# GpSimd's 2048-column products cut into quarters, and a new order table, in a two-layer hybrid decoder on eight cores

## The chip, the cores and the metric

The kernel runs on all eight NeuronCores of one Trainium2 chip. Each core has its own TensorE (PE), VectorE (DVE), ScalarE (ACT), GpSimd (POOL) and SyncE (SP, which here only issues DMAs), and sixteen DMA engines. The cores do not talk to each other: each takes one prompt of the batch and sixteen of the decode sequences. The metric is the device time of the slowest core, in microseconds (us).

## The reference

One step of a two-layer recurrent decoder. Layer 0 runs Mamba-2 SSD heads and Griffin RG-LRU blocks side by side, layer 1 runs GLA and HGRN2 heads side by side; each layer ends in a layer norm, a squared-ReLU MLP and another layer norm.

```python
for layer in range(DEPTH):                      # DEPTH = 2
    if layer % 2 == 0: mixed, ... = _even_mixer(h, ...)   # SSD + RG-LRU
    else:              mixed, ... = _odd_mixer(h, ...)    # GLA + HGRN2
    h = _layer_norm(ALPHA * h + mixed, ...)
    h = _layer_norm(ALPHA * h + _sq_relu_mlp(h, w1, w2), ...)

# every recurrence, per chunk, for a decode sequence with a state s that comes from outside:
o = einsum('bthk,bhkv->bthv', q_c, s)
s = s * exp(bl_c)[..., None] + einsum('bshk,bshv->bhkv', k_c, v_c)
```

`D_MODEL` is 1024, `D_FF` 4096, the prompt has 2048 + 16 tokens, and a core has 16 decode sequences of 8 tokens with their own states. The product `s * exp(bl_c)` of these sixteen states is what the first part of the change is about.

## The kernel before

The tokens of a core are cut into five tiles: four of 512 columns and a short one of 144 (the last 16 of the prompt and the 128 decode tokens). A tile goes through layer 0 as pass 0 to 4 and through layer 1 as pass 5 to 9 (`p` in the code), so passes 4 and 9 are the short ones. Activations lie with features on the 128 partitions and tokens on the columns. A pass has a mixer (input projections `cv`, `z`, `rg1.g` or `c0a`, `c0b`; then the recurrences), an output projection `op` (eight items of 16 matmuls), a layer norm (`lsm`, `lnAm`, `lnBm`), and the MLP: 32 items `p1` of 8 matmuls (hidden features, `bank<-hbm_s,wf_s`) and 16 items `p2` of 16 matmuls (`bank<-hid_s,wf_s`), then the second norm (`lsf`, `lnAf`, `lnBf`). The mixer of pass p+1 does not need the MLP of pass p within a layer, only the carried recurrent states, so the two may be laid side by side.

Weights are float32 in HBM. During the first passes GpSimd's queue issues 126 DMAs `wc` (`wbf<-wts`) that convert 1 MB pieces to bfloat16 in HBM, and SP's queue loads a converted piece of 0.5 MB (`wm`, `wf`) into a ring of five or four buffers each time that it is used.

Every engine has one instruction stream, and its order is written out by hand as a table of words, `ORDER` (lines 205 to 594): a word `kind.i.part` is one item, and the n-th time that it stands there it means the n-th pass. `BANKS` gives each item of PE its PSUM bank, in the same order. Each item waits on semaphores for what it needs, and as an engine runs its items in order, an item that waits holds back all that stand behind it.

In the short pass of each layer, GpSimd's items `sv` (pass 4, eight of them) and `su` (pass 9, sixteen) multiply a state of 128 x 2048 float32 by its decays, and `bm` (pass 4, two) and `km` (pass 9, twelve) spread a 128 x 128 block over the sixteen sequences under a mask, also 128 x 2048. The convolution `cv` on VectorE (`conv`, tile name `xc` or `xr`) is four multiply-adds in a row for each of 20 channels.

Constants `cb_s` (identity, masks, selectors in bfloat16) come in by the item `lc` on GpSimd's queue; the first tile's activations `hbx_s` by `hx`, the gate weights `wax_s` by `lw`.

Of the kernel before, what the change touches and what calls it, by code (L numbers as in the profile page):

```python
# [210 lines left out]
rg1.0.i0 rg1.0.r0 rg1.1.g1 rg1.0.r1 gn.1 rg1.0.i1 cv.15 rg1.1.i0 rg1.1.r0 rg1.2.g0 cv.16 rg1.2.g1 cv.17 rg1.1.r1 rg1.1.i1 rg1.2.r0 rg1.2.i0 rg1.3.g0
cv.18 rg1.2.r1 rg1.2.i1 cv.19 rg1.3.g1 rg1.3.i0 rg1.3.r0 rg1.3.r1 rg1.3.i1 op.0 op.1 op.2 op.3 lsm.1.x lsm.0 lsm.1.s lsm.2 lsm.3.s lsm.3.x op.4 lsm.4
dt.0 s2.0.e s2.1.e s2.2.e s2.3.e s1.0.g0 s1.0.g1 s2.4.e dt2.0.t dt2.0.e s2.5.e op.5 lsm.5.s lsm.5.x op.6 lsm.6 op.7 lsm.7.s lsm.7.x s2.6.e cv.0 cv.1
s2.7.e cv.2 cv.3 bt.0 bt.1 cv.4 cb.0 cb.1 s1.1.g1 cv.5 s1.0.x s2.0.u cv.6 s3.0.i s1.1.x s1.1.g0 s3.0.y cv.7 s2.1.u s1.2.g0 cv.8 s3.1.i s1.2.g1 s3.1.y
# [2526 lines left out]
```

## Time and profile before

| what | value |
|---|---|
| runs, median (range) | 2782.21 us (2780.43 to 2782.24) |
| profiled execution, its own time | 2781.02 us |
| its span, slowest core (core 5) | 2778.9 us |
| spans of the eight cores | 2764.9 to 2778.9 us |
| busy share PE, DVE, ACT, POOL | 85%, 66%, 59%, 28% |

The time of the profiled execution is its span and 2.1 us around it. Busy shares are means over stages that differ much; the table by stage is the more useful view. A busy PE is not a PE at its peak, since a matmul counts as busy for longer at the low clock.

### The profile page before, as it was taken

Reading aid. Unit: us, or ns where it says so; the run is one execution under the profiler, and the core shown is the slowest. Engines: PE = TensorE matmul, PEld = TensorE weight load, DVE = VectorE, ACT = ScalarE, POOL = GpSimd, SP = SyncE. Lnnn points to the kernel's source line nnn. Section 1 sums busy time; section 2 is a strip of 40 time slices with the busy share of each in tenths; the row PEclk is TensorE's granted clock in tenths of the full one; section 3 lists DMA queues with packets and bytes.
Section 4 is the critical chain, followed back from the end, with each engine's and each line's share of the span. In section 5 each row is a group of like instructions: output and inputs, shape, how many; then the busy total and the mean of one; then the engine's idle time right before and its main releaser. Section 6 shows DMA issues by size and latency. Waiting matters only on the chain.

```text
span 2778.9 us, 51153 instructions; the slowest of 8 cores (2764.9 to 2778.9 us)
## 1 busy us (share of the span) xinstructions
PE 2367.0 (85%) x14844; PEld 1238.4 (45%) x14844; DVE 1828.7 (66%) x3323; ACT 1653.2 (59%) x2931; POOL 783.0 (28%) x896
## 2 busy tenths in 40 slices
PE   3754686998988998958899889999999999978985
PEld 1421242444433453434456645545554555444555
DVE  3785687467664898685777746655676565756673
ACT  2464348444563658532778847865787476856553
POOL 2244134312153225442322210212021110225550
PEclk8877798999999999969999999999999999989998
DMA  9999987888799896666876844353645443668887
GB/s 149 170 141 174 151 138 144 171 170 154 182 217 191 175 202 172 195 168 188 253 184 202 254 144 150 116 167 123 189 131 152 140 132 116 217 216 271 303 289 251
DMA packets 123421, 503.78 MB, mean 181 GB/s; under 512 B 13824, under 2 KB 14352, under 8 KB 113936
## 3 DMA queue, kind: packets, MB, share of 16 engines
q1 hardware_dynamic: 101808, 420.04, 50.4%
q0 software_dynamic: 21344, 80.48, 21.7%
q8 instruction: 129, 2.11, 0.3%
q14 instruction: 140, 1.15, 0.2%
HBM read 535.64 MB, written 111.35 MB: 233 GB/s over the span
## 4 chain that ended last, share of the span: by engine, by line
PE 54%; DVE 16%; DMA 9%; issue 9%; ACT 9%; POOL 2%; DVEq 1%; another core or an unknown queue 0%; ACTq 0%; SPq 0%; POOLq 0%
PE bank L1162 54%; DVE xc L1933 4%; DMA wf_s<-wbf 3%; DMA wm_s<-wbf 3%; ACT L1507 2%; DMA hbx_s<-hsp 2%; DVE xc L1930 1%; DVE h L1933 1%; DVE Sx L1933 1%; DMA wbf<-wts 1%; DVE h L1925 1%; DVE bp L1936 1%; DVEq L708 1%; ACT dec L1509 1%; DVE gs L1933 1%
## 5 line engine op out<-in xcount | busy, mean ns | idle before, releaser
L1162 PE MATMUL bank<-hbx_s,wm_s 128*128 128x512 bf16 (+1 forms) x3040 | 640.0, 362 | 38.7 <-DMA wm_s<-wbf 25.2
L1162 PE MATMUL bank<-hbm_s,wf_s 128*128 128x512 bf16 (+1 forms) x2560 | 512.1, 355 | 28.5 <-DMA wf_s<-wbf 16.2
L1162 PE MATMUL bank<-hid_s,wf_s 128*128 128x512 bf16 (+1 forms) x2560 | 507.8, 353 | 19.0 <-DMA wf_s<-wbf 6.5
L1162 PEld LDWEIGHTS bank<-hbx_s,wm_s 128*128 128x128 bf16 x3040 | 280.8, 101 | 328.1 <-issue 88.7
L1507 ACT ACT_TABLE_LOAD x284 | 364.4, 1283 | 84.9 <-PE bank L1162 35.5
L1162 PEld LDWEIGHTS bank<-hbm_s,wf_s 128*128 128x128 bf16 x2560 | 235.4, 100 | 269.7 <-issue 49.2
L1162 PEld LDWEIGHTS bank<-hid_s,wf_s 128*128 128x128 bf16 x2560 | 232.0, 99 | 259.4 <-issue 39.7
L1162 PE MATMUL bank<-yT_s,wm_s 128*128 128x512 bf16 (+1 forms) x1280 | 249.5, 355 | 35.6 <-POOL yT_s L2346 32.2
L1509 ACT ACTIVATE rl<-bank 128x512 f32<-128x512 f32 (+1 forms) x320 | 168.2, 531 | 187.8 <-PE bank L1162 180.4
L1933 DVE SCALAR_TENSOR_TENSOR h<-h,bank 128x512 f32<-128x512 f32 (+1 forms) x160 | 97.0, 607 | 223.0 <-PE bank L1162 222.3
L1925 DVE TENSOR_TENSOR hid_s<-bank,rl 128x512 bf16<-128x512 f32 (+1 forms) x256 | 148.1, 590 | 134.1 <-ACT rl L1509 126.9
L1933 DVE SCALAR_TENSOR_TENSOR xc<-u,pcol_s,xc 128x512 f32<-128x512 f32 (+2 forms) x288 | 193.1, 671 | 30.9 <-DVE xc L1933 0.7
L1162 PEld LDWEIGHTS bank<-yT_s,wm_s 128*128 128x128 bf16 x1280 | 117.4, 99 | 164.1 <-issue 48.7
L1162 PE MATMUL bank<-wm_s,hbx_s 128*128 128x128 bf16 (+3 forms) x1728 | 142.1, 239 | 3.5 <-DVE hid_s L1925 1.1
L1509 ACT ACTIVATE lnqm<-h 128x512 bf16<-128x512 f32 (+1 forms) x80 | 44.0, 566 | 166.6 <-DVE h L1933 99.3
L2515 POOL CAST ktb<-kf 128x512 bf16<-128x512 f32 (+1 forms) x60 | 37.7, 628 | 337.1 <-DVE kf L1925 293.1
L1162 PEld LDWEIGHTS bank<-wm_s,hbx_s 128*128 128x128 bf16 (+1 forms) x1728 | 122.1, 98 | 19.6 <-issue 7.0
L2509 POOL TENSOR_SCALAR kf<-kf,dcol_s 128x512 f32<-128x512 f32 (+1 forms) x40 | 50.3, 1257 | 250.1 <-ACT lf L1509 249.9
L2346 POOL TENSOR_TENSOR lnxm<-h 128x512 bf16<-128x512 f32 (+1 forms) x40 | 45.9, 1150 | 263.6 <-DVE h L1933 238.3
L2346 POOL TENSOR_TENSOR lnxf<-h 128x512 bf16<-128x512 f32 (+1 forms) x40 | 49.6, 1242 | 173.5 <-DVE h L1933 167.6
L2346 POOL TENSOR_TENSOR kte<-kf,E 128x512 bf16<-128x512 f32 (+1 forms) x72 | 64.1, 897 | 113.5 <-DVE kf L1925 52.8
L1936 DVE TENSOR_TENSOR_SCAN bp<-cm_s,lf 128x512 f32<-128x512 f32 (+1 forms) x60 | 67.3, 1122 | 36.0 <-ACT lf L1509 33.0
(268 smaller groups left out, 4025.5 us busy)
## 6 DMA issues: line engine op xcount, KB each, us to landing
wf_s<-wbf SPq DMA_DIRECT2D x320, 512.0 KB, 5.3
wm_s<-wbf SPq DMA_DIRECT2D x310, 512.0 KB, 6.8
wbf<-wts POOLq DMA_DIRECT2D x126, 512.0 KB, 13.2
h<-hin SPq DMA_DIRECT2D x4, 2048.0 KB, 21.9
hsp<-h SPq DMA_DIRECT2D x4, 2048.0 KB, 9.8
...
```

Source lines behind the costliest of these rows:

```text
L708: self.e.wait_ge(sem, v)
L1162: return e.matmul(out, lhsT=lhsT, rhs=rhs, start=start, stop=stop)
L1507: e.preload_act_table_set(TABLES[want])
L1509: return e.activation(out=out, in_=in_, func=func, **kw)
L1925: return e.tensor_tensor(out=out, in0=a, in1=b, op=op)
L1930: return e.tensor_scalar(out=out, in0=a, scalar1=s1, scalar2=s2, op0=op0, op1=op1)
L1933: return e.scalar_tensor_tensor(out=out, in0=a, scalar=s, in1=b, op0=op0, op1=op1)
L1936: return e.tensor_tensor_scan(out=out, data0=d0, data1=d1, initial=init, op0=ALU.mult, op1=ALU.add)
L2346: return e.tensor_tensor(out=out, in0=a, in1=b, op=op)
L2509: e.tensor_scalar(out=kf, in0=kf, scalar1=dc("noml", i - 4), scalar2=dc("oml", i - 4), op0=ALU.mult, op1=ALU.add).then_inc(me, 1)
L2515: e.tensor_copy(out=V["ktb"][:, :], in_=V["kf"][:, :]).then_inc(me, 1)
```

## The change

In `pool_program`, each product of 2048 columns is issued as four instructions of 512 columns; the semaphore is raised by the last of them, so nobody is released sooner than by a whole product. And the whole of `ORDER` and `BANKS` is replaced by other numbers. The items are the same; only their places differ.

```diff
--- before.py
+++ after.py
@@ ORDER, PE's first line (one of some 390 lines that are replaced) @@
-dt.0 dt2.0.t dt2.0.e cv.0 cv.1 cv.2 cv.3 z.0 cv.4 cb.0 cb.1 z.1 cv.5 s1.0.x bt.0 s1.0.g0 s1.1.g0 s1.0.g1 s2.0.u s1.1.g1 s1.2.g1 s1.3.g1 z.2 s2.0.e
...
@@ pool_program @@
                     o = seqs(V["Sn"][i % 2][:, :])
-                    tt(o, o, V["eblS"][:, 0:16].unsqueeze(2).broadcast_to([128, 16, 128]), ALU.mult).then_inc(me, 1)
+                    for q in range(0, 16, 4):
+                        mul = tt(o[:, q:q + 4, :], o[:, q:q + 4, :], V["eblS"][:, q:q + 4].unsqueeze(2).broadcast_to([128, 4, 128]), ALU.mult)
+                    mul.then_inc(me, 1)
                 elif kind == "su":
...
                     c = 1 + (8 * (i % 2) if u < 4 else 0)
-                    tt(o, o, V["eb"][u % 2][:, c:c + m].unsqueeze(2).broadcast_to([128, m, 2048 // m]), ALU.mult).then_inc(me, 1)
+                    for q in range(0, m, m // 4):
+                        scale = V["eb"][u % 2][:, c + q:c + q + m // 4].unsqueeze(2).broadcast_to([128, m // 4, 2048 // m])
+                        mul = tt(o[:, q:q + m // 4, :], o[:, q:q + m // 4, :], scale, ALU.mult)
+                    mul.then_inc(me, 1)
                 elif kind == "bm":
...
-                    tt(seqs(V["Bm"][:, :]), V["Btok"][i][:, 128:256].unsqueeze(1).broadcast_to([128, 16, 128]),
-                       seqm.unsqueeze(2).broadcast_to([128, 16, 128]), ALU.mult).then_inc(me, 1)
+                    for q in range(0, 16, 4):
+                        mul = tt(seqs(V["Bm"][:, :])[:, q:q + 4, :], V["Btok"][i][:, 128:256].unsqueeze(1).broadcast_to([128, 4, 128]),
+                                 seqm[:, q:q + 4].unsqueeze(2).broadcast_to([128, 4, 128]), ALU.mult)
+                    mul.then_inc(me, 1)
...
```

`km` is changed as `bm` is.

**GpSimd's queue at the start.** The rows are GpSimd's instructions and DMA issues in program order. Before:

```order
L2368 DMA wdt_s<-wdt 128x640
L2369 MEMSET tail 128x60
L2373 DMA wax_s<-rg_w 128x2048
L2401 DMA hbx_s<-hin 128x4096
L2379 DMA wbf<-wts 128x2048 x8
L2371 DMA cb_s<-cbits 128x1952
```

And now:

```order
L2368 DMA wdt_s<-wdt 128x640
L2369 MEMSET tail 128x60
L2401 DMA hbx_s<-hin 128x4096
L2371 DMA cb_s<-cbits 128x1952
L2373 DMA wax_s<-rg_w 128x2048
L2379 DMA wbf<-wts 128x2048 x8
```

The activations and the constants now go ahead of the gate weights and of the first eight conversions.

**PE in the mixer of pass 1, where the MLP of pass 0 begins.** `bank<-hbm_s,wf_s` is the first MLP product (8 matmuls an item), `MT,wax_s` the gates of the RG-LRU at the mixer's end, `xc`, `xdte`, `Sb` and `MT,xdp` the SSD heads in its first half. Before, the first MLP rows stand among the last gates:

```order
L1162 MATMUL bank<-yT_s,cb_s 128x512 x4
L1162 MATMUL bank<-MT_0_119,wax_s 128x512 x2
L1162 MATMUL bank<-MT_0_120,wax_s 128x512 x2
L1162 MATMUL bank<-hbx_s,wm_s 128x512 x8
L1162 MATMUL bank<-hbm_s,wf_s 128x512 x16
L1162 MATMUL bank<-hbx_s,wm_s 128x512 x8
L1162 MATMUL bank<-MT_0_119,wax_s 128x512 x2
```

Now they stand among the SSD heads:

```order
L1233 MATMUL bank<-cm_s,xc_0_103 128x128 x4
L1162 MATMUL bank<-hbx_s,wm_s 128x512 x8
L1162 MATMUL bank<-xdte_0_109,Btok_0_97 128x128 x4
L1162 MATMUL bank<-bsp_88,cb_s 128x512
L1162 MATMUL bank<-CT_0_95,Sb_122 128x128 x4
L1233 MATMUL bank<-cm_s,xc_0_104 128x128 x4
L1162 MATMUL bank<-hbm_s,wf_s 128x512 x8
L1162 MATMUL bank<-xdte_0_110,Btok_0_97 128x128 x4
```

Between the first output projection of pass 0 and that of pass 1, PE had 16 items `p1` of pass 0 and now has 28 `p1` and 8 `p2`. Between those of pass 1 and pass 2 it had 48 `p1` and 28 `p2`, and now has 36 and 22. In each later stage the two tables differ by at most 3 items of the MLP.

**GpSimd at the first state products of pass 4.** `Bm` is the item `bm.0`, `eblS` marks `sv.0` and `sv.1`. Before:

```order
L2355 COPY tailo_176<-u_4_146 128x48
L2346 TENSOR_TENSOR Bm_183<-Btok_4_142,cb_s 128x2048
L2346 TENSOR_TENSOR h_0_61<-h_0_61,eblS_178 128x2048
L2346 TENSOR_TENSOR Sn_4_182<-Sn_4_182,eblS_178 128x2048
L2426 COPY u_4_147<-tail 128x3
```

And now:

```order
L2346 TENSOR_TENSOR lnxm_71<-h_1_62 128x512
L2346 TENSOR_TENSOR h_0_61<-h_0_61,eblS_178 128x512 x4
L2346 TENSOR_TENSOR lnxm_72<-h_1_62 128x512
L2346 TENSOR_TENSOR Sn_4_182<-Sn_4_182,eblS_178 128x512 x4
L2354 COPY tailo_176<-u_4_146 128x3
```

The three products no longer stand in a row, and each state product is four rows of 512 columns. In the same pass, PE's first item of the MLP of pass 3 stood behind the SSD items of the fourth head pair and now stands ahead of the first. On ScalarE the new order needs 296 table loads where there were 284.

## Rows read from the trace of the kernel before

**Rows 1.** The page: busy time by engine, then the stretches' PE clock and DMA.

```profile
PE 2367.0 (85%) x14844; PEld 1238.4 (45%) x14844; DVE 1828.7 (66%) x3323; ACT 1653.2 (59%) x2931; POOL 783.0 (28%) x896
...
PEclk8877798999999999969999999999999999989998
DMA  9999987888799896666876844353645443668887
```

**Rows 2.** Windows, cut where each pass's first output projection starts.

```profile
core 5: us, PE busy (x) PEld busy (x) DVE busy (x) ACT busy (x) POOL busy (x), PEclk, DMA share, GB/s
0.00:246.00 246.00, 122.39 (x606) 59.00 (x606) 164.87 (x280) 119.67 (x186) 93.58 (x132) 0.79 0.99 158
246.00:513.00 267.00, 191.03 (x884) 85.13 (x885) 180.00 (x300) 143.66 (x226) 94.09 (x124) 0.85 0.88 149
513.00:865.00 352.00, 321.89 (x1593) 149.13 (x1592) 221.10 (x365) 172.66 (x286) 99.67 (x125) 0.96 0.87 180
...
1139.00:1403.00 264.00, 212.53 (x1305) 107.45 (x1303) 184.02 (x463) 127.52 (x308) 90.50 (x146) 0.86 0.73 208
...
1880.00:2158.00 278.00, 269.39 (x1683) 141.85 (x1682) 178.43 (x297) 195.52 (x323) 47.91 (x41) 1.00 0.49 150
...
2435.00:2685.00 250.00, 221.30 (x1696) 121.46 (x1694) 169.08 (x299) 154.51 (x293) 123.15 (x78) 0.94 0.84 273
2685.00:2779.00 94.00, 58.99 (x712) 48.50 (x710) 40.78 (x114) 31.15 (x90) 9.91 (x11) 0.89 0.76 256
```

**Rows 3.** Timeline of PE: start, length, instruction, in brackets the idle time before.

```profile
21.38 3.37 PE L1162 MATMUL bank<-hbx_s,wdt_s 128*80 128x512 bf16 x8 [21.38 <-DMA hbx_s<-hin]
...
45.98 3.61 PE L1162 MATMUL bank<-hbx_s,wm_s 128*128 128x512 bf16 x16 [0.33 <-DMA wm_s<-wbf]
...
72.46 1.09 PE L1233 MATMUL bank<-cm_s,xc 128*128 128x128 f32 x4 [8.09 <-DMA cb_s<-cbits]
```

**Rows 4.** The chain that ended last, from 765 to 860 us: start, length.

```profile
769.80 12.61 DMA wm_s<-wbf
...
795.01 19.91 DMA wm_s<-wbf
...
833.43 25.69 DMA wf_s<-wbf
```

**Rows 5.** Timelines of GpSimd and of VectorE, in pass 4.

```profile
1179.39 3.74 POOL L2346 TENSOR_TENSOR Bm<-Btok,cb_s 128x2048 bf16<-128x2048 bf16 x1 [1.18 <-ACT Btok L1509]
1183.09 3.60 POOL L2346 TENSOR_TENSOR h<-h,eblS 128x2048 f32<-128x2048 f32 x1
1187.17 3.61 POOL L2346 TENSOR_TENSOR Sn<-Sn,eblS 128x2048 f32<-128x2048 f32 x1 [0.48 <-ACT eblS L1509]
...
1180.40 2.76 DVE L1930 TENSOR_SCALAR xc<-u,pcol_s 128x16 f32<-128x16 f32 x1
1183.28 7.54 DVE L1933 SCALAR_TENSOR_TENSOR xc<-u,pcol_s,xc 128x16 f32<-128x16 f32 x3
...
1342.43 3.43 DVE L1925 TENSOR_TENSOR tmp<-CB,sT 128x16 f32<-128x16 f32 x1 [0.17 <-DVE rg_bsp L1925]
```

**Rows 6.** The tile xc on VectorE, duration min/median/max in ns: passes 0 to 3, then pass 4.

```profile
L1933 DVE SCALAR_TENSOR_TENSOR xc<-u,pcol_s,xc x192: 750/751/1720, 44.4 to 1083.9; 128x512 f32<-128x512 f32 x192
...
L1933 DVE SCALAR_TENSOR_TENSOR xc<-u,pcol_s,xc x90: 233/350/3910, 1183.3 to 1370.4; 128x16 f32<-128x16 f32 x45, 128x128 f32<-128x128 f32 x45
```

**Rows 7.** Timeline of VectorE in pass 9, and the tile kf there (ns).

```profile
2471.12 2.80 DVE L1925 TENSOR_TENSOR h<-h,lnmeanm 128x512 f32<-128x512 f32 x1 [1.21 <-ACT lnmeanm L1509]
...
2670.58 3.71 DVE L1925 TENSOR_TENSOR kf<-kf,E 128x144 f32<-128x144 f32 x1
...
L1925 DVE TENSOR_TENSOR kf<-kf,E x12: 290/1514/3705, 2465.9 to 2670.6; 128x144 f32<-128x144 f32 x12
```

**Rows 8.** GpSimd's groups by shape: busy us, mean ns, idle before them.

```profile
L2346 POOL TENSOR_TENSOR Y<-ebs,xc 128x512 f32<-128x512 f32 x32 | 44.2, 1383 | 101.9 <-DVE ebs L1933 62.1 <-DVE xc L1933 29.9 <-DVE yT_s L1933 10.0
L2346 POOL TENSOR_TENSOR km<-ktok,cb_s 128x2048 bf16<-128x2048 bf16 x12 | 43.4, 3621 | 24.8 <-PE bank L1162 21.9 <-ACT ktok L1512 2.9
...
L2346 POOL TENSOR_TENSOR Y<-ebs,xc 128x144 f32<-128x144 f32 x8 | 4.3, 533 | 31.9 <-DVE xc L1933 31.8
```

**Rows 9.** Windows inside pass 4, columns as in rows 2.

```profile
1180.00:1192.00 12.00, 2.87 (x33) 2.63 (x30) 11.44 (x8) 3.16 (x6) 10.30 (x3) 0.70 0.63 195
1192.00:1250.00 58.00, 37.44 (x286) 20.05 (x284) 45.80 (x142) 21.42 (x75) 18.57 (x46) 0.62 0.64 164
```

**Rows 10.** ScalarE's table loads, from the page's groups.

```profile
L1507 ACT ACT_TABLE_LOAD x284 | 364.4, 1283 | 84.9 <-PE bank L1162 35.5
```

More of the change, by code:

```diff
@@ L211 @@
[L211 to L214, printed above, removed]
@@ new lines @@
+p1.31 c3.7 c0a.7.q c0a.8.q c0a.9.q c0a.9.k c2.7.s c0b.8.v0 c0b.9.g0 c0b.9.v0 c0b.10.g0 c2.8.s c4.7 c2.8.k p2.8 c5.7 c0b.11.g0 c2.9.s c0a.10.k c3.8
+c2.9.k p2.9 lsf.0 c0a.10.q c4.8 c3.9 p2.10 lsf.1.s c0b.10.v0 c4.9 c5.8 p2.11 lsf.1.x c5.9 lsf.2 c0a.11.k c2.10.k c2.10.s p2.12 lsf.3.x lsf.3.s
+c0a.11.q c0b.11.v0 lsf.4 c3.10 p2.13 p2.14 p2.15 lsf.5.x lsf.5.s lsf.6 c4.10 c2.11.s c2.11.k lr.0 lsf.7.s lsf.7.x c3.11 c5.10 c4.11 c5.11 op.0
+c0a.0.gk op.1 op.2 op.3 op.4 op.5 c0a.1.gk op.6 c0a.0.k c0b.0.v0 c2.0.k c0a.0.q op.7 c3.0.u lsm.1.x lsm.3.x c0a.2.gk c0a.3.gk lsm.0 lsm.1.s su.0.a
@@ new lines @@
+c2.4 c4.3.q0 c0a.5.s c4.3.q c0a.5.l c0b.5.v c3.4.b0 p1.2 c1.5.l p1.3.r c5.3 c3.4.b1 c3.4.b2 c3.4.b c1.5.e2 c1.5.e1 c0a.6.t p1.4 p1.5.r p1.6 c4.4
+c3.5.b0 c0b.6.v c0a.6.s c2.5 c5.4 p1.7.r p1.8 p1.9.r c0a.6.l c3.5.b1 p1.10 c3.5.b2 c3.5.b p1.11.r c1.6.l c1.6.e2 p1.12 c4.5 p1.13.r c1.6.e1 p1.14
+c3.6.b0 c0b.4.t0 c2.6 c0b.5.t0 c3.6.b1 c3.6.b2 c3.6.b c0a.7.s c0a.7.l c5.5 c0a.7.t p1.15.r c1.7.e2 c1.7.e1 c1.7.l c0b.7.v c4.6 c0b.6.t0 c0a.8.s
+c0a.8.t c0a.8.l c2.7 c5.6 c0b.8.v c1.8.l c3.7.b0 c1.8.e2 c0a.9.t c3.7.b1 c3.7.b2 c1.8.e1 c3.7.b c0b.7.t0 c0a.9.s c4.7 c2.8 c0a.9.l c0b.9.v c5.7
@@ new lines @@
+p2.13 c3.10 p2.14 p2.15 c2.11 c3.11 lnAf.0 c5.10 lnBf.0.d lnBf.1.d lnBf.0.m lnBf.1.m lnBf.2.d c5.11 lnBf.2.m lnBf.3.d lnBf.4.d lnBf.3.m lnBf.4.m
+lnBf.5.d op.0 lnBf.5.m c1.0.scan lnBf.6.d lnBf.7.d c1.0.l lnBf.6.m op.1 lnBf.7.m op.2 op.3 op.4 op.5 c1.1.scan op.6 c1.0.k c1.0.q op.7 su.0.a
+c1.2.scan su.0.b c2.0 c1.1.q c1.1.k c1.1.l su.0.c lnBm.0.d lnAm.0 su.0.d su.1.a su.1.b c1.3.scan c1.2.q c1.2.k lnBm.0.m c2.1 su.1.c su.1.d c2.2
+lnBm.1.d c0b.0.g0 lnBm.1.m lnBm.2.d c0b.0.g1 lnBm.2.m c0b.1.g0 lnBm.3.d lnBm.4.d c0b.1.g1 lnBm.3.m lnBm.4.m lnBm.5.d lnBm.6.d lnBm.5.m lnBm.6.m
@@ L523 @@
+p2.1 p2.2 p2.3 p2.4 p2.5 p2.6 p2.7 p1.16 p1.17.s p1.18 p1.19.s p1.20 p1.21.s p1.22 p1.23.s p1.24 p1.25.s p1.26 p1.27.s p1.28 p1.29.s p1.30 p1.31.s
+p2.8 p2.9 p2.10 p2.11 p2.12 p2.13 p2.14 p2.15 lnBf.0.d lnAf.0 lnBf.1.d lnBf.2.d lnBf.3.d lnBf.4.d lnBf.0.m lnBf.1.m lnBf.2.m lnBf.3.m lnBf.4.m
+lnBf.5.d lnBf.6.d lnBf.5.m lnBf.6.m lnBf.7.d lnBf.7.m
 """,
     "pool": """
[L525 removed]
@@ L2494, in pool_program @@
                         w.wait_ge(*at("pe_su", p, state_units(i - 1)[-1], "d"))
-                    tt(seqs(V["km"][:, :]), V["ktok"][:, 128:256].unsqueeze(1).broadcast_to([128, 16, 128]),
-                       seqm.unsqueeze(2).broadcast_to([128, 16, 128]), ALU.mult).then_inc(me, 1)
+                    for q in range(0, 16, 4):
+                        mul = tt(seqs(V["km"][:, :])[:, q:q + 4, :], V["ktok"][:, 128:256].unsqueeze(1).broadcast_to([128, 4, 128]),
+                                 seqm[:, q:q + 4].unsqueeze(2).broadcast_to([128, 4, 128]), ALU.mult)
+                    mul.then_inc(me, 1)
                 elif kind in ("lsm", "lsf"):
```

736 lines of the change are left out of this document (363 added, 373 removed), and 30 rows, old and new, of the table BANKS.

## The prediction

> **What bounds the kernel now.** I read the page first, for whether one engine bounds it. PE is busy 2367 of 2779 us and idle 412; the stretches of low clock and of a nearly full DMA share lie together at the start, and one low stretch stands alone in the middle [rows 1]. So the middle and the end are close to PE's own speed, and the losses must be looked for by stage. The windows, cut where each pass's output projection begins, give them [rows 2]: PE idles 124 us before 246 us, 76 in the mixer of pass 1 (246 to 513), 30 in the next stage, 51 in the mixer of the short pass 4 (1139 to 1403), 29 in that of pass 9 (2435 to 2685) and 35 at the end. A full pass of layer 1 idles 9 of 278 us at clock 1.00: there is nothing to win in such a stage. No engine is full in the lossy ones: in 246 to 513 VectorE works 180 of 267 us, PE 191 at clock 0.85, ScalarE 144, and the DMA engines 0.88. That stage is a chain of latencies with no other work laid beside it, and near the limit of the DMA engines. In pass 4 the clock falls to 0.62 for 58 us in which PE is busy 37 [rows 9]. There the timelines show why VectorE is late [rows 5]: one of its instructions on 16 columns takes 2.8 us, three more 7.5 us, each ending as a 2048-column product of GpSimd ends. The median of these instructions in pass 4 is 350 ns [rows 6].
>
> **The products in quarters.** In pass 4 seven VectorE instructions are stretched so, to 2.8 to 3.9 us, 24.1 us together; the first and the last stand in [rows 5]. Their own length is about 0.25 us each, so 22 us are waiting. In pass 9 there are fifteen of 1.8 to 3.7 us, 42.8 us together, first and last in [rows 7], where the short form of the same instruction takes 0.29; 38 us are waiting. What a quarter would still cost is bounded by the full passes, where GpSimd's ops have 512 columns: the longest of 192 instructions on xc there took 1.72 us against 0.75 undisturbed [rows 6], so at most 1.0 us a time. If each of the 22 is still held 0.7 us on average, the waiting falls from 60 to 15 us: 17 us of VectorE's time saved in pass 4 and 28 in pass 9. Not all of it is on the path. In 1180 to 1192 it is: PE is busy 2.9 of 12 us [rows 9]. I take 12 of the 17. In pass 9 PE is busy 221 of 250 [rows 2], so most of the waiting is covered by the MLP of pass 8; I take 10 of the 28. Bounds for both together: 0 and 45.
>
> The Trainium skill says the same of these waits (SBUF — State Buffer, "Who interferes with whom"): VectorE instructions with two SBUF inputs and GpSimd's share a port pair, which whoever starts first holds for the whole instruction. The rule works both ways, and this speaks against the change: VectorE may now step in between the quarters and lengthen the product. By the rule alone both effects are to be expected, and the sum would keep the 22 us less the third rival's price below.
>
> GpSimd itself pays. From 144 to 512 columns its addition on Y goes from 533 to 1383 ns [rows 8]: 2.3 ns a column and a fixed 0.2 us. Three more fixed parts for each of 38 products are 0.6 us a product, 23 us. At the other end, a quarter costs as much as a 512-column addition, 1.38 us, so 5.5 us for 3.6 [rows 8], 1.9 us a product and 72 us in all. GpSimd is busy 91 of 264 us in pass 4's stage and 123 of 250 in pass 9's [rows 2], so nothing queues for long. But a product's own users (the state updates on VectorE, then the stores and next loads on SP's queue) get it 0.6 to 1.9 us later. I take 3 us on the path for that; bounds 0 and 15.
>
> **The start.** PE waits 8.1 us for `cb_s`, until 72.5 us, since its load stands behind eight conversions [rows 3]. It now goes ahead of them. In exchange every conversion starts later by one transfer, so the first weights come some 5 us later than the 39 us of before; what is left is 8.1 - 5 = 3 us. Bounds -5 and 8.
>
> **MLP work laid beside the mixer of pass 1.** The order moves 12 items of 8 matmuls and 8 items of 16 out of the stage after 513 us into that of 246 to 513: 224 matmuls. Sixteen take 3.61 us back to back at the full clock [rows 3], with 0.14 of it the tail of the last one, so 0.217 us each and 48.6 us together. PE has 76 us idle there [rows 2] to take them. The stage after loses that work less what comes back into it from the stages behind (2 items of 16): 42 us. It is 352 us long with PE busy 322, VectorE 221, so PE sets its length and 42 us come off, if the DMAs follow. Do they? The full passes of layer 1 move about 73 weight pieces and three transfers of activations in 278 us at a share of 0.49 [rows 2]: 136 us, about 1.7 us a piece. The moved items bring 15 pieces more before the projection of pass 1, 25 us of DMA time, on 0.88 of 267 = 235 us (and the stage before is at 0.99). 260 of 267 is 0.97. At such a share the chain shows what a late piece costs: 12.6, 19.9 and 25.7 us between 769 and 860 us [rows 4]. I take it that the stage of pass 1 becomes 15 us longer, so 27 us are left. Bounds: -46 (second rival) and 42.
>
> **Pass 4's order.** Eight items of pass 3's MLP (64 matmuls, 14 us) now stand ahead of the third head pair, where PE had 21 us idle and ran at half the full clock for most of the rest [rows 9]; the three products in a row are pulled apart. The first product's chain is the same otherwise. I take 6 us beyond the above; bounds -10 and 20.
>
> **The rest.** Twelve more table loads of 1.28 us are 15 us of ScalarE [rows 10], which is busy 1653 of 2779; spread over ten passes and behind PE, nothing; without that cover 15 us. The banks follow the new order, and a bank that is freed late would stop PE for a microsecond or two at a time; I see no side. For layer 1's full passes the two orders have the same PE work by stage, and PE idles 9 us in each: 0, bounds -15 and 10.
>
> **The sum** against the profiled execution, 2781.0 us: 12 + 10 - 3 + 3 + 27 + 6 = 55 us, so 2726. The runs' median is 1.2 us higher, 2727. The terms were each read where they are largest, and savings that overlap (the clock, the same idle time in pass 4 counted under two edits) are worth less together: I give 5 us back and say 2732.
>
> **The rivals.**
> - Only the quarters work (chance 0.17). The DMA engines are so full until 513 us that what PE does earlier is paid by late pieces, and 27 becomes 0. For it: shares of 0.99 and 0.88 [rows 2]. Against: three fewer conversions fall between the two projections. 2732 + 27 = 2759.
> - The weights hold back the mixer, and the kernel is slower (0.11). PE's and SP's queues are in order; a `wf` piece that comes late now stands in front of the SSD heads of pass 1, which before had no MLP piece among them. If seven of the fifteen more pieces are late by the 12.6 us of the mildest late one [rows 4], that is 88 us against the 42 that come off later: -46 where I had 27. 2732 + 73 = 2805. It decides from six such pieces on: 76 us late turn my 55 of gain into a loss.
> - The quarters bring nothing (0.14). VectorE takes the port between the quarters, at up to 0.75 us an instruction [rows 6] three times a product: 2.3 us on each of 38, and the state chain of pass 9 (28 products, 63 us on 123 of 250) becomes the bound as often as the waits did. Against: the longest wait on both sides is then under 2 us. 12 and 10 become 0: 2732 + 22 = 2754.
> - The gains cancel against stalls that the new order makes elsewhere, within 0.2% (0.06): 2782.
>
> **How the numbers follow.** My forecast, both parts at work, has 0.52: 2732, its own range 2705 to 2750. The first and third rivals lie below 2776 and are faster too. A measurement of this kernel tells about 0.2%, 5.6 us, from no change. Faster: 0.52 + 0.17 + 0.14 = 0.83; the same 0.06; slower 0.11. The range takes in the forecast's bounds and the two milder rivals: 2698 to 2776.
>
> **What would show it.** In the changed kernel's profile: no VectorE instruction of 16 or 144 columns over 2 us in passes 4 and 9, and GpSimd's quarters at 0.95 to 1.4 us; no wait for `cb_s` at PE; PE idle under 45 us in the stage of pass 1's mixer, whose length stays within 267 + 25, and the next stage 305 to 320 us; the low clock near 1200 us shorter; full layer 1 passes at 265 to 278 us. I am wrong if PE waits for `wf_s` for tens of microseconds before 513, if the first conversions' delay moves the whole start by more than 5 us, or if the layer 1 passes lose their even pace.

## The result, and the profile after

The changed kernel takes 2748.0 us in the median (2744.6 to 2757.1, 4 runs), the kernel before 2782.2: a ratio of 0.9875, with a 95% interval of 0.9841 to 0.9909. I had said 2732. The profiled execution took 2745.6 us. Where one half of the cores (0 to 3, or 4 to 7) ran at a lower clock I read the other half, and for four experiments (the new first two stages, the banks kept, the banks alone, the start alone) I give the longest of cores 0 to 3 beside the ratio, since cores 4 to 7 of the kernel before were some 20 us slower in that session.

"Item" and "unit" mean the same below: one word of `ORDER`, for the MLP 8 or 16 matmuls.

This is the page of the changed kernel, for [rows 1] and [rows 10]. PE has 11 us less busy time, VectorE 41 less, GpSimd 23 more; there are twelve more table loads, as the order said.

```profile
PE 2356.2 (86%) x14844; PEld 1243.3 (45%) x14844; DVE 1788.2 (65%) x3323; ACT 1666.2 (61%) x2943; POOL 805.5 (29%) x1010
...
L1507 ACT ACT_TABLE_LOAD x296 | 379.8, 1283 | 87.4 <-PE bank L1162 50.0
```

The windows, cut where each pass's output projection begins, with the columns of [rows 2]:

```profile
core 3: us, PE busy (x) PEld busy (x) DVE busy (x) ACT busy (x) POOL busy (x), PEclk, DMA share, GB/s
0.00:251.00 251.00, 127.54 (x606) 58.79 (x606) 163.98 (x280) 125.61 (x190) 95.33 (x135) 0.78 0.99 158
251.00:527.00 276.00, 222.45 (x1102) 104.55 (x1103) 189.21 (x312) 153.73 (x243) 95.13 (x121) 0.90 0.95 169
527.00:832.00 305.00, 278.15 (x1408) 130.90 (x1407) 209.67 (x346) 170.87 (x277) 100.47 (x123) 0.96 0.84 177
832.00:1126.00 294.00, 253.61 (x1316) 120.94 (x1315) 221.83 (x364) 180.29 (x288) 96.75 (x119) 0.95 0.81 180
1126.00:1368.00 242.00, 203.54 (x1281) 103.45 (x1280) 157.06 (x445) 112.59 (x289) 88.83 (x174) 0.89 0.74 217
...
2102.00:2392.00 290.00, 275.37 (x1710) 145.01 (x1708) 181.22 (x299) 200.44 (x328) 48.98 (x43) 0.99 0.45 145
2392.00:2652.00 260.00, 235.58 (x1731) 130.03 (x1729) 139.06 (x290) 150.79 (x290) 134.07 (x158) 0.92 0.81 269
```

Two rows of the kernel before (core 5) that [rows 2] leaves out, the stages of pass 3 and pass 8:

```profile
865.00:1139.00 274.00, 256.53 (x1344) 122.05 (x1342) 208.03 (x340) 169.33 (x272) 96.17 (x114) 0.99 0.79 180
...
2158.00:2435.00 277.00, 270.05 (x1696) 143.18 (x1695) 173.26 (x285) 186.95 (x313) 44.69 (x43) 1.00 0.47 150
```

Set the lengths against these and [rows 2]: the first stage is 5 us longer (251 for 246), that of pass 1 9 us longer, the next 47 shorter, and the stage of pass 4 22 shorter. The stage of pass 3 grew from 274 to 294 us, the stage of pass 8 by 13 and that of pass 9 by 10: none of these three losses was in my sum. In pass 9 VectorE's busy time fell from 169 to 139 us, as forecast, and the stage is longer all the same.

VectorE's waits behind the products are down to about the length of one quarter. These are the tiles xc in pass 4 and kf in pass 9 again, duration min/median/max in ns, for [rows 6] and [rows 7]: 1.12 and 1.09 us at most, where 3.91 and 3.71 stood.

```profile
L1933 DVE SCALAR_TENSOR_TENSOR xc<-u,pcol_s,xc x96: 233/350/1123, 1158.4 to 1340.9; 128x16 f32<-128x16 f32 x48, 128x128 f32<-128x128 f32 x48
...
L1925 DVE TENSOR_TENSOR kf<-kf,E x12: 295/302/1091, 2418.7 to 2640.4; 128x144 f32<-128x144 f32 x12
```

And GpSimd's quarters, in the groups by shape (for [rows 8]): 1.05 to 1.07 us each, so 4.2 to 4.3 a product for 3.6.

```profile
L2346 POOL TENSOR_TENSOR Sn<-Sn,eblS 128x512 f32<-128x512 f32 x16 | 16.3, 1048 | 2.3 <-ACT eblS L1509 1.8 <-DMA Sn<-st_ssd 0.6
...
L2346 POOL TENSOR_TENSOR km<-ktok,cb_s 128x512 bf16<-128x512 bf16 x44 | 45.7, 1070 | 24.7 <-PE bank L1162 23.5 <-ACT ktok L1512 1.2
```

What PE waits for in the stage of pass 0 of the changed kernel, which grew: us in total, times, longest.

```profile
PE bank L1162 <- DMA hbx_s<-hin: 17.2, 1, 17.2
...
PE bank L1162 <- ACT ebs L1509: 11.4, 2, 6.9
...
PE bank L1162 <- DVE nbsp L1929: 8.8, 1, 8.8
```

The wait for `cb_s` [rows 3] is not there. In the stage of pass 3 one wait of 17.7 us for the last columns of `yT_s`, the tile that the output projection reads, is new. VectorE's timeline shows what comes before it (start, length), then PE's:

```profile
1113.67 6.30 DVE L1933 SCALAR_TENSOR_TENSOR h<-h,pcol_s,lnrstdf 128x512 f32<-128x512 f32 x8
...
1120.68 1.28 DVE L1936 TENSOR_TENSOR_SCAN ebs<-dec,hcar,rg_xdte 128x512 f32<-128x512 f32 x1
...
1123.52 6.43 PE L1162 MATMUL bank<-yT_s,wm_s 128*128 128x512 bf16 x16 [17.69 <-POOL yT_s L2346]
```

The eight instructions on `h` are the norm behind the MLP of pass 2 (`lnBf`); the scan behind them belongs to pass 3's last recurrence, and its result goes through GpSimd into `yT_s`. In the old order VectorE does this norm only after that recurrence, under the output projection. So the new order takes work of pass 4's stage into that of pass 3, ahead of what PE needs.

### The profile page after: what moved, and what is told of

The parts are those of the page before. It is cut to its first block, busy times and chain, and to the rows that moved or that the text cites. A ratio compares the mean times of both kernels' runs of the same rounds, so it can differ in the third digit from the quotient of the medians.

```text
span 2744.0 us, 51334 instructions; the slowest of 8 cores (2716.7 to 2744.0 us)
## 1 busy us (share of the span) xinstructions
PE 2356.2 (86%) x14844; PEld 1243.3 (45%) x14844; DVE 1788.2 (65%) x3323; ACT 1666.2 (61%) x2943; POOL 805.5 (29%) x1010
## 4 chain that ended last, share of the span: by engine, by line
PE 54%; DMA 12%; DVE 11%; ACT 10%; issue 9%; POOL 2%; another core or an unknown queue 1%; DVEq 0%; ACTq 0%; SPq 0%; POOLq 0%
PE bank L1162 53%; DMA wm_s<-wbf 4%; DMA wf_s<-wbf 3%; ACT L1507 3%; DMA wbf<-wts 3%; DVE xc L1933 2%; DVE h L1933 1%; DMA h<-st_gh 1%; DVE h L1925 1%; DVE bp L1936 1%; DVE xc L1930 1%; ACT CB L1509 1%; DMA gh_s<-Sng 1%; ACT rl L1509 1%
## 5 line engine op out<-in xcount | busy, mean ns | idle before, releaser
L1162 PE MATMUL bank<-hbm_s,wf_s 128*128 128x512 bf16 (+1 forms) x2560 | 519.5, 357 | 21.4 <-DMA wf_s<-wbf 9.8
L1162 PE MATMUL bank<-hid_s,wf_s 128*128 128x512 bf16 (+1 forms) x2560 | 502.1, 351 | 13.4 <-DMA wf_s<-wbf 12.1
L1162 PE MATMUL bank<-yT_s,wm_s 128*128 128x512 bf16 (+1 forms) x1280 | 256.0, 360 | 61.5 <-POOL yT_s L2346 54.1
L1933 DVE SCALAR_TENSOR_TENSOR xc<-u,pcol_s,xc 128x512 f32<-128x512 f32 (+2 forms) x288 | 185.4, 644 | 30.7 <-DVE xc L1933 0.5
L1162 PEld LDWEIGHTS bank<-wm_s,hbx_s 128*128 128x128 bf16 (+1 forms) x1728 | 124.0, 99 | 30.7 <-issue 15.6
L2518 POOL TENSOR_SCALAR kf<-kf,dcol_s 128x512 f32<-128x512 f32 (+1 forms) x40 | 59.2, 1480 | 205.9 <-ACT lf L1509 205.8
L1930 DVE TENSOR_SCALAR xc<-u,pcol_s 128x512 f32<-128x512 f32 (+1 forms) x96 | 64.2, 669 | 52.1 <-POOL Y L2346 27.5
## 6 DMA issues: line engine op xcount, KB each, us to landing
wbf<-wts POOLq DMA_DIRECT2D x126, 512.0 KB, 15.7
h<-hsp SPq DMA_DIRECT2D x4, 2048.0 KB, 11.3
```

Of the source, the lines that this page charges most:

```text
L1162: return e.matmul(out, lhsT=lhsT, rhs=rhs, start=start, stop=stop)
L1930: return e.tensor_scalar(out=out, in0=a, scalar1=s1, scalar2=s2, op0=op0, op1=op1)
L1933: return e.scalar_tensor_tensor(out=out, in0=a, scalar=s, in1=b, op0=op0, op1=op1)
L2518: e.tensor_scalar(out=kf, in0=kf, scalar1=dc("noml", i - 4), scalar2=dc("oml", i - 4), op0=ALU.mult, op1=ALU.add).then_inc(me, 1)
```

## The experiments

Stage lengths below are medians over the eight cores of the profiled execution, cut where the first unit of each pass's output projection ends, so that they can be compared within 1 to 3 us; "end" runs to the core's last instruction. "New" and "old" are the orders of the changed kernel and of the one before.

| kernel | 0 | 1 | 2 | 3 | 4 | 5+6 | 7 | 8 | 9 | end |
|---|---|---|---|---|---|---|---|---|---|---|
| before | 251 | 266 | 351 | 274 | 261 | 475 | 273 | 277 | 252 | 92 |
| changed | 256 | 272 | 301 | 292 | 240 | 463 | 273 | 290 | 257 | 88 |
| quarters alone | 250 | 266 | 348 | 274 | 259 | 473 | 273 | 277 | 253 | 92 |
| order alone | 253 | 270 | 299 | 289 | 243 | 463 | 273 | 291 | 258 | 87 |
| new to pass 2 | 252 | 270 | 299 | 280 | 259 | 473 | 273 | 278 | 252 | 92 |
| products cut | 250 | 266 | 347 | 274 | 251 | 474 | 273 | 276 | 248 | 92 |
| new then old, banks kept | 253 | 270 | 298 | 289 | 241 | 469 | 273 | 278 | 252 | 93 |

**The quarters alone.**

```diff
 elif kind == "sv":
-    tt(o, o, V["eblS"][:, 0:16].unsqueeze(2)..., ALU.mult).then_inc(me, 1)
+    for q in range(0, 16, 4):
+        mul = tt(o[:, q:q + 4, :], o[:, q:q + 4, :], V["eblS"][:, q:q + 4].unsqueeze(2)..., ALU.mult)
+    mul.then_inc(me, 1)
```

(and so in su, bm and km; both tables of the kernel before)

> The old order with GpSimd's products of 2048 columns in quarters, nothing else. My account of the gain (the interleave of stages 0 to 2 and, for less, the quarters): the quarters shorten the stage of pass 4 by 5 to 15 us and that of pass 9 by 0 to 10 us, so 2760 to 2775 us. The rival that the quarters bring all of the gain: 2748. The rival that they bring nothing, because what waits behind the lock is not on the path: 2782 to 2785 us. In every case no VectorE instruction of these two passes lasts over 2 us.

Measured: a ratio of 1.0001 to the kernel before (0.9992 to 1.0010). The quarters alone bring nothing clear of the noise, where I had said 2760 to 2775 us. The windows of passes 4 and 9 show where it went; the reader is to compare them with the rows of [rows 2] for the same stages:

```profile
core 4: us, PE busy (x) PEld busy (x) DVE busy (x) ACT busy (x) POOL busy (x), PEclk, DMA share, GB/s
1140.00:1398.00 258.00, 206.03 (x1271) 106.33 (x1293) 174.54 (x454) 127.38 (x308) 95.36 (x176) 0.87 0.69 211
2422.00:2674.00 252.00, 218.76 (x1624) 121.34 (x1648) 142.55 (x292) 152.32 (x289) 130.40 (x154) 0.92 0.78 262
```

VectorE gives up 27 us in pass 9 and the stage keeps its length. VectorE was busy 169 of 250 us there before, and PE 221 [rows 2]: shorter waits on VectorE turned into idle time of VectorE. One of VectorE's instructions in pass 4 lasted 4.3 us all the same (last section).

**The order alone.**

```diff
-    for q in range(0, 16, 4):
-        mul = tt(o[:, q:q + 4, :], o[:, q:q + 4, :], V["eblS"][:, q:q + 4].unsqueeze(2)..., ALU.mult)
-    mul.then_inc(me, 1)
+    tt(o, o, V["eblS"][:, 0:16].unsqueeze(2)..., ALU.mult).then_inc(me, 1)
```

(the changed kernel with whole products, as before)

> The changed kernel's order with each product of 2048 columns in one instruction, as before. My account: stages 0 to 3 as in the changed kernel (-13 us against the kernel before), pass 4 loses the 5 to 15 us that the quarters gave, so 2755 to 2770 us. If the quarters bring nothing: 2748. If this order leans on them (it was laid out for quarters): over 2775.

Measured: 2744.9 us, 0.9889 (0.9869 to 0.9910). The order has all of the gain that can be told from noise. Pass 4's stage is 243 us with whole products and 240 with quarters, and 261 and 259 with the old order: 2 to 3 us is what they give there, about as much as the stages can be compared to. My account named the right stages for the gain and put 10 to 20 us too much on the quarters.

**The new order to pass 2, the old one behind it.** On PE, around the seam:

```diff
-... lsf.1.s lsf.2 lsf.3.x lsf.3.s dt.0 p2.12 p2.13 op.0 op.1 dt2.0.t dt2.0.e op.2    (new)
+... lsf.1.s lsf.2 dt.0 op.0 op.1 op.2 lsf.3.x op.3 op.4 lsf.3.s dt2.0.t              (new until op.0 of pass 2, then old)
```

> The new order up to the output projection of the third full pass (the first 832 us), the old order behind it, quarters throughout. My account: this holds the whole gain of the interleave (+5, +9 and -47 us in its three stages, together -33) and drops the stage of pass 3 that grew by 20 us; with the quarters of pass 4 some -10: 2735 to 2745 us. The rival that the gain of the long third stage is only borrowed from the fourth (more MLP work done early, none left to fill it) gives the 20 us back there also in the old order: 2755 to 2765 us.

Measured: 2739.6 us, 0.9870 (0.9845 to 0.9894); the changed kernel's ratio is 0.9875. The first three stages keep their gain: 821 us against 864 with the old order. The forecast time is met, but not by the stages it was made of: pass 3's falls from 292 to 280, and pass 4's rises from 240 to 259. Stages 3 and 4 together take 539 us here, 532 in the changed kernel and 535 before. The loss of 18 to 20 us in the stage of pass 3 and the gain of 21 in that of pass 4 are one shift across the cut, worth 3 us.

**Mixed stages.** As above, but the old order for the stage of pass 3 only, the new one from there to the projection of pass 7, and the old one for the rest.

```diff
-... lsf.7.s lsf.7.x rg1.3.g0 dt.0 op.0 dt2.0.t s2.0.e op.1 op.2 lsm.1.x op.3             (pass 3, new)
+... lsf.5.x lsf.5.s p2.15 lsf.6 lsf.7.s lsf.7.x op.0 dt2.0.t s2.0.e op.1 op.2 lsm.1.x    (pass 3, old and then new)
```

> The new order up to the third full pass's output projection, the old one for the stage behind it (pass 3), the new one from there to the output projection of pass 7, the old one for the last two stages; quarters throughout. If the losses of the new order belong to the order inside these stages (+20 in the stage of pass 3, +13 and +10 in the last two) this is 2748 - 43 = 2705 us, and I take 2700 to 2720. If the losses are paid for gains elsewhere (work carried over from one stage to the next), it is 2740 to 2755 us.

Measured: 0.9900 (0.9880 to 0.9921), some 2751 us. The time is in the second range (2740 to 2755), but neither account had the reason. The last two stages have the old order's lengths (278 and 251 us), so the losses there do belong to the order inside them. The stage of pass 3 took 301 us and pass 4's 248, 549 together, 14 to 17 more than either order through both, and the stage of pass 7, ahead of the second seam, 280 for 273. PE has the same items up to pass 3's projection as in the kernel before this one, but VectorE has the norm of pass 2 ahead of the last recurrences, as in the changed kernel; PE on core 0 waits 22 us for it, and not at all in the kernel before this one:

```profile
1118.93 5.25 PE L1158 MATMUL bank<-yT_s,wm_s 128*128 128x512 bf16 x16 [22.13 <-POOL yT_s L2342]
```

**The products on the states cut to a quarter.** This kernel works out only the first quarter of the columns of the 24 products.

```diff
-                    for q in range(0, 16, 4):
+                    for q in (0,):
...
-                    for q in range(0, m, m // 4):
+                    for q in (0,):
```

> The old order; of the 24 products on the carried states, 8 in pass 4 and 16 in pass 9, only the first quarter of the columns is worked out (the other three are left out, so these states and what follows from them are not the reference's). GpSimd loses some 75 us of work and VectorE the waits behind it. If the lock and the time of these products are on no path, as the quarters suggest, it is at most 5 us under 2779, so 2774 to 2780. If they are on the path but the quarters lost on their own length what they freed, it is 2755 to 2768 us.

Measured: 2768.2 us, 0.9979 (0.9960 to 0.9998), between the two ranges (2774 to 2780, and 2755 to 2768) and at the edge of the second; against the quarters alone 14 us less by the stages and 0.2% in the runs. Windows of passes 4 and 9 on core 1, columns as above: GpSimd lost 26 and 44 us, the stages 8 and 5 us (259 to 251, 253 to 248).

```profile
1137.00:1389.00 252.00, 207.17 (x1305) 105.75 (x1305) 170.96 (x462) 127.09 (x308) 69.48 (x152) 0.88 0.72 220
2413.00:2662.00 249.00, 220.30 (x1677) 120.73 (x1678) 139.95 (x296) 155.40 (x294) 86.58 (x111) 0.94 0.80 273
```

So the length of these products bounds little: taking away three quarters of the work gives 6 to 14 us. I had credited shorter waits on them with 22.

**The MLP let into the gaps, old order of the mixers.** On PE, pass 1, from s1.3.g1 to s2.4.u:

```diff
-s1.3.g1 z.1 s1.3.x s3.2.y s2.3.u cv.9 s3.3.i s1.4.g1 z.2 z.3 s1.5.g1 s1.4.g0 s3.3.y cv.10 s1.4.x z.4 z.5 s2.4.u
+s1.3.g1 z.1 s1.3.x s3.2.y s2.3.u p1.3 p1.4 p1.5 p1.6 p1.7 p1.8 p1.9 p1.10 p1.11 cv.9 s3.3.i s1.4.g1 z.2 z.3 s1.5.g1 s1.4.g0 p1.12 s3.3.y cv.10 s1.4.x z.4 z.5 s2.4.u
```

> The old order of the mixers of passes 0 to 2, in which the MLP of pass 0 starts as soon as TensorE has a gap in the mixer of pass 1: 37 of its 48 units now stand ahead of pass 1's output projection, against 16 in the old order and 36 in the new one. Products in quarters, all later passes in the old order. If the interleave by itself is the gain, the first three stages end at about 829 us as in the new order (869 before), and the time is 2740 to 2755 us. If it takes the new order of the mixer's own units to make room for it, the stage of pass 1 grows by over 15 us, the first three end at 850 us or later, and the time is 2760 to 2780 us.

Measured: 1.0254 (1.0239 to 1.0269), slower than I allowed either theory. PSUM banks had been handed out anew in this kernel, which costs some 40 us from pass 3 on (42 here, 41 in the run with the banks alone, below); but the first three stages lost 33 us by themselves, some 25 without the banks' share. Core 0, the stage of pass 1; the same core with the quarters alone, passes 1 and 2; and in the changed kernel:

```profile
core 0: us, PE busy (x) PEld busy (x) DVE busy (x) ACT busy (x) POOL busy (x), PEclk, DMA share, GB/s
254.00:571.00 317.00, 244.66 (x1115) 108.04 (x1114) 194.56 (x324) 155.97 (x246) 93.41 (x122) 0.86 0.74 144
```

```profile
249.00:514.00 265.00, 187.98 (x881) 84.34 (x880) 185.29 (x307) 143.52 (x226) 92.86 (x122) 0.86 0.85 149
514.00:860.00 346.00, 320.02 (x1598) 149.10 (x1596) 218.63 (x360) 172.69 (x286) 99.21 (x125) 0.97 0.80 182
```

```profile
254.00:527.00 273.00, 220.34 (x1101) 104.50 (x1100) 189.20 (x312) 153.63 (x243) 93.36 (x118) 0.90 0.96 170
527.00:826.00 299.00, 275.85 (x1411) 130.46 (x1410) 212.64 (x351) 170.88 (x277) 100.46 (x123) 0.97 0.85 183
```

The first column less PE's busy time is PE's idle time. In the stage of pass 1 it is 77 us with the old order, 72 with the units let in, 53 in the changed kernel. So units were added and the idle time stayed. Two things go with that, and they were not tried apart. Nine units stand in one row ahead of cv.9 and hold it back for 15.7 us, where the changed kernel has one to four between units of the mixer. And PE waits 15.5 us for `hid_s` and `h`, which are not among its longest waits with the quarters alone:

```profile
380.73 15.70 PE L1162 MATMUL bank<-hbm_s,wf_s 128*128 128x512 bf16 x72
...
PE bank L1162 <- DVE h L1933: 8.2, 4, 3.7
PE bank L1162 <- DVE hid_s L1925: 7.3, 2, 6.0
...
564.23 7.08 PE L1162 MATMUL bank<-yT_s,wm_s 128*128 128x512 bf16 x19 [5.98 <-DVE hid_s L1925]
```

The last row is a matmul that does not read `hid_s`: it waits until VectorE has read its bank. PE's matmuls also take longer, 245 us for 1115 as against 220 for 1101, at a clock of 0.86 for 0.90.

**The MLP held back, new order of the mixers.** On PE, pass 1:

```diff
-s1.3.x p1.0 s2.3.u s3.2.y p1.1 s3.3.i s1.5.g1 s1.5.g0 s2.5.e p1.2 cv.10 p1.3 s3.3.y s1.4.x z.4 p1.4 s2.4.u
+s1.3.x s2.3.u s3.2.y s3.3.i s1.5.g1 s1.5.g0 s2.5.e cv.10 s3.3.y s1.4.x z.4 s2.4.u
```

> The new order with one thing changed back and further: no unit of pass 0's MLP stands ahead of pass 1's output projection (36 of 48 in the new order, 16 in the old), all of them come behind it. If the interleave is the gain, the stage of pass 1 is shorter than the 276 us of the new order, by 15 to 30 us, the stage behind it is longer by 60 us or more, and the time is 2780 to 2810 us, no better than before. If the new order gains by something else, it stays at 2750 to 2760 us.

Measured: 1.0235 (1.0219 to 1.0250), banks anew here too. The stages of passes 1 and 2 take 256 and 396 us, as against 272 and 301. Core 0:

```profile
255.00:511.00 256.00, 159.16 (x745) 73.49 (x744) 173.96 (x290) 132.20 (x201) 94.71 (x118) 0.78 0.78 132
511.00:903.00 392.00, 355.52 (x1765) 165.69 (x1763) 227.93 (x372) 195.92 (x319) 102.22 (x123) 0.97 0.69 168
```

61 us of PE's work in the stage of pass 1 (220 for 159) cost that stage 16 us of length. Taken out, they cost the next one 95. So the gain is lost without the interleave, and by more than all of it: the first three stages take 907 us, for 829 in the changed kernel and 868 before. The first theory holds in its direction and its stages. The time, some 2842 us, is above its 2780 to 2810; the later stages are 28 us longer than the changed kernel's with the banks handed out anew.

**The new first two stages, then the old order.** On PE, at pass 1's output projection:

```diff
-p1.24 p1.25 p1.26 p1.27 op.0 op.1 lsm.0 dt.0 lsm.1.s op.2 lsm.1.x op.3 op.4 dt2.0.t    (new)
+p1.24 p1.25 p1.26 p1.27 dt.0 op.0 op.1 op.2 dt2.0.e op.3 op.4 dt2.0.t lsm.1.x lsm.0    (new until here, then old)
```

> The new order up to pass 1's output projection (36 of the 48 units of pass 0's MLP ahead of it), the old order of the rest behind it; quarters; PSUM banks handed out anew up to pass 3's output projection, since those of the two tables don't fit together at the seam. If the gain is the work that the new order moves into the stage of pass 1, the old order's next stage, relieved of 20 units, ends it at 825 to 840 us (864 with the old order throughout), and the time is 2745 to 2760 us. If the new order's own arrangement of pass 2's mixer carries the gain, the next stage stays near 345 us and the time is 2780 us or more. A term for the banks, which the run with new banks alone measures, comes on top.

Measured: 0.9998 (0.9968 to 1.0027), and on cores 0 to 3 2780 us for 2775. Nothing is left of the gain. The stage of pass 1 is 274 us, for 272 in the changed kernel; the next is 336 us on cores 0 to 3, 12 less than the old order's 348, where 42 had been expected. Core 0, that stage, and what PE waits for in it; then what it waited for in the same stage with the quarters alone:

```profile
528.00:866.00 338.00, 277.99 (x1345) 127.99 (x1369) 211.20 (x348) 164.77 (x274) 99.79 (x126) 0.93 0.83 169
```

```profile
PE bank L1162 <- ACT dec L1509: 9.7, 2, 9.1
PE bank L1162 <- DMA wm_s<-wbf: 8.8, 4, 5.1
...
PE bank L1162 <- ACT CB L1509: 4.0, 1, 4.0
PE bank L1233 <- DVE xc L1933: 4.0, 2, 3.1
```

```profile
PE bank L1156 <- DMA wm_s<-wbf: 8.1, 3, 5.3
...
PE bank L1156 <- ACT lnqf L1503: 3.9, 3, 2.2
```

PE is busy 278 us in place of 320, and idle 60 in place of 26. The units that had gone ahead were the cover of pass 2's mixer: without them PE waits for its tiles (`dec`, `CB`, `xc`), which it did not before. The banks, new here too, have some 4 us in this. So the move pays only together with a new arrangement of the stage it leaves: this kernel and the one with the new order to pass 2 differ in that stage's order (and in the banks, from pass 0 to 3), and by 1.3%.

**New then old.** The new order up to the projection of pass 6, the old one from there, banks handed out anew; then the same with the banks of each order's own table.

```diff
-... c0a.0.gk c0a.1.gk c0a.2.gk lsf.2 lsf.3.s p2.13 op.0 op.1 lsm.0    (pass 6, banks kept)
+... c0a.2.gk p2.13 lsf.0 lsf.1.s lsf.2 lsf.3.s op.0 op.1 lsm.0        (pass 6, banks anew)
-BANKS = 0123456701 2345050505 0505065076 5067015305 6720576503 ...    (kept, renamed at the seam)
+BANKS = 0123456701 2345050505 0505605760 5761035761 2056102743 ...    (anew)
```

> The new order up to the output projection of pass 6, the old order from there to the end; quarters throughout. From the stages as measured: the new order has passes 5 and 6 in 463 us against 475, the old one passes 7 to 9 in 802 us against 821. If stages keep their lengths at this seam: 2747 - 18 = 2725 to 2735 us, faster than both. If what the old order gains in the last stages is paid for in passes 5 and 6: 2740 to 2750 us.

> The same two orders as in the run of the new order up to pass 6 and the old one behind it, with each tile's PSUM bank as its own table has it (renamed at the seam), in place of banks handed out anew. If that run's stages of the old order were longer (pass 9's by 15 us) for their banks, it comes to 2725 to 2738 us here, faster than both kernels. If the seam itself cost them, it stays at 2755 to 2770 us.

Measured: 0.9944 (0.9911 to 0.9978), 2762 us, with banks anew, above both ranges that I had given (2725 to 2735, and 2740 to 2750); 2729.3 us, 0.9784 (0.9748 to 0.9820) with the banks kept, as expected. On cores 0 to 3 it takes 2728 us for 2775, a ratio of 0.983, and that is the fairer figure: 1.7% under the kernel before. It is the fastest kernel of the study, by some half a per cent under the changed one, which the intervals do not settle. The two kernels of this pair also differ in eight places of PE's order and five of ScalarE's at the seam; that the banks cost the later stages is shown by the next experiment. Its last stages are the old order's (278 and 252 us for 290 and 257), its early ones the new order's.

**The banks alone.** The old order, and only the digits that give each PSUM tile its bank changed, 1677 of 1926:

```diff
-0123456701 2345670123 4657121037 2072341031 2512762706 7602442112 4162767237 5630743747 ...
+0123456701 2345670123 4567120371 2340712360 7245075037 0153773443 7140340360 2456075075 ...
```

> The old order word for word, quarters, and only the PSUM bank of each tile changed: of the free banks each takes the one used longest ago, by a rough timetable. If the banks explain why the runs with banks handed out anew had the later stages of the old order longer, these grow by the same here: 6 us in the stage of pass 5, 15 in that of pass 9, some 35 in all from pass 3 on, and the time is 2810 to 2825 us. If banks don't matter, 2775 to 2782 us.

Measured: 1.0175 (1.0123 to 1.0227), and 1.017 on cores 0 to 3 (2821 us for 2775), for the same instructions in the same order on every engine. On cores 4 to 7 of the profiled execution the stages grow by 9 us in pass 3, 6 in pass 5, 4 in passes 6 and 8, 11 in pass 9, 44 in all. Core 7 in the stage of pass 9, banks anew, with what PE waits for; and the same core with the quarters alone:

```profile
2453.00:2715.00 262.00, 222.02 (x1707) 121.86 (x1706) 142.18 (x297) 154.87 (x293) 137.70 (x161) 0.95 0.78 267
...
PE bank L1162 <- DVE yT_s L1925: 9.1, 4, 2.9
PE bank L1162 <- DVE h L1925: 5.5, 10, 1.2
...
2649.11 3.40 PE L1162 MATMUL bank<-hbm_s,wf_s 128*128 128x512 bf16 x8 [2.87 <-DVE yT_s L1925]
```

```profile
2419.00:2670.00 251.00, 223.59 (x1710) 123.37 (x1708) 143.74 (x297) 154.61 (x293) 136.50 (x160) 0.93 0.82 274
...
PE bank L1156 <- DVE h L1919: 4.0, 9, 1.2
```

PE's work is the same and the clock no lower: the stage's 11 us more are idle time of PE (40 for 27 us), and 9 us of waits are for `DVE yT_s`. The last row shows what kind: the matmul does not read `yT_s`; VectorE's instruction `yT_s<-bank,gs` reads a bank, and only then is the bank free.

**The start alone.** GpSimd's queue of the kernel before:

```diff
-ld.0 lw.0 hx.0 wc.0 wc.1 wc.2 wc.3 wc.4 wc.5 wc.6 wc.7 lc.0 ts.0.b
+ld.0 hx.0 lc.0 lw.0 wc.0 wc.1 wc.2 wc.3 wc.4 wc.5 wc.6 wc.7 ts.0.b
```

> The kernel before with one thing changed: GpSimd's queue starts the load of the activations and the two tables of constants ahead of the first eight pieces of weights, as in the new order. By my forecast the wait for the constants (8.1 us) goes and the first weights come 5 us later: the first stage is 3 us shorter, the time 2776 to 2780 us. By the measured first stage of the new order (5 us longer) the late weights cost more than the wait gave: 2780 to 2787 us.

Measured: the first stage is 245 us, 6 less than before; the ratio of 0.9973 (0.9932 to 1.0014) is too wide to show that by itself; on cores 0 to 3 the kernel takes 2767 us for 2775. What PE waits for in it: no `cb_s`, 15.6 us for the activations in place of 21.4 [rows 3], and 11.8 for the first weights.

```profile
PE bank L1156 <- DMA hbx_s<-hin: 15.6, 1, 15.6
...
PE bank L1156 <- DMA wm_s<-wbf: 11.8, 2, 8.7
PE bank L1186 <- DVE dexp L1919: 11.3, 1, 11.3
```

## Why the prediction was near, and where its steps missed

The total was 2748 for a forecast of 2732, inside the range and faster as said. Its terms did worse than their sum. By the stages' medians the change gives -5 us in pass 0, 43 in passes 1 and 2, -18 in pass 3, 21 in pass 4, 12 in passes 5 and 6, -13 in pass 8, -5 in pass 9 and 4 at the end, where I had 27 for passes 1 and 2 and 19 for the quarters. That a term 16 us too small made up for one 19 us too large and for stages that I had at nothing is luck. The range's lower end, 2698, is worked out from no row.

- **The quarters, 12 + 10 - 3 = 19 us: measured 0 with the old order, 2 to 3 in pass 4's stage.** The first half of the step held for the most part: VectorE's long instructions ended with the products, and they are shorter. VectorE's busy time in pass 4's stage fell by only 6 us with the quarters alone (181 to 175 us in 1142 to 1402), where I had 17, and by 30 in pass 9's, where I had 28, and a product costs 0.6 us more, my lower bound (both orders). That the waits shrank with the length of the instruction they stood behind fits what the Trainium skill says of the lock (SBUF — State Buffer, "Who interferes with whom"), that it is held for the whole instruction; the trace agrees, but for one instruction that four quarters held up (last section). What failed is above all the step from VectorE's time to the stage's. I took 12 of 17 for a 12 us window in which PE was mostly idle. The stage gave 2 to 3 us. In pass 9, PE was busy 221 of 250 us and I had written that most is covered; all of it was. Leaving out three quarters of the work of the 24 products on the states gives 6 to 14 us in all. The rival "the quarters bring nothing" had the size right, but not the reason: a product grew by 0.6 us, not by 2.3.
- **The start, 3 us: measured 6 by itself, and the stage became 5 us longer.** The wait for `cb_s` went, and the activations came 4 to 6 us earlier, which I had not counted. The new order of pass 0 then loses 7 to 11 us that I had at nothing (252 to 256 us for 245). What goes with it: PE waits 11.4 us for `ebs`; its wait of 8.8 us for `nbsp` stands in the place of 11.3 for `dexp` and is no loss; PE is busy 131 us in 256 at a clock of 0.77, for 126 in 245 at 0.83 with the start alone; and ScalarE loads four more tables in that stage, 28 for 24. Which of the items of pass 0 costs it (PE's `s1` items of four head pairs now stand ahead of the first convolution) was not tried.
- **MLP work beside the mixer of pass 1, 27 us: measured 38 by the two stages of the slowest cores, 43 by the medians of eight.** The two sizes were close: +9 for +15 and -47 for -42. The mechanism was half of it. I held that a stage in which PE is busy 322 of 352 us shortens by what is taken out of it. With the old order behind the seam it shortened by 12 of 42 and PE waited for the mixer of pass 2. PE's busy share had been made of the very units that were moved. The new order had that stage planned anew as well, and only both together pay. PE was idle 54 us in the stage of pass 1, where I had said under 45.
- **The DMA engines as the price of it: right.** The share rose from 0.88 to 0.95 (0.97 forecast), PE waits 7.5 us for `wm_s` in the stage of pass 1 and for `wf_s` not by tens of microseconds. The slower rival did not come.
- **Pass 4's order, 6 us:** the low stretch near 1200 us did get shorter (in 1192 to 1250 us PE is busy 50 of 58 us at a clock of 0.82, for 37 at 0.62). The stage is 20 us shorter, the one ahead of it as much longer, together 3 us with the quarters' share in them. VectorE does the norm of pass 2 ahead of pass 3's last recurrences now, so its work moved across the cut; a gain is only one if its neighbours keep their lengths.
- **Layer 1's full passes, 0:** passes 5 to 7 gave 12 us, pass 8 took 13; right in the sum, and not in its parts. Pass 8's stage of 290 us is outside the 265 to 278 that I had named, and I had named such a loss of even pace as a sign of being wrong. That passes 8 and 9 lose by their order is shown by the old order in their place; which unit does it was not tried. PE waits 3.3 us for `yT_s` and 3.0 for `Sbg` in pass 8 where it was 0.5 and nothing listed before.
- **The banks, "I see no side": not tested for this change's own table**, but a table of banks alone moved the time of the old order by 1.75%, more than the whole change. A term that I wrote off with a microsecond or two at a time can be the largest.
